# Differential attention in a hybrid decoder block: paired 64-row score matmuls, a position table added in the maximum pass, one exponent per row and map

## The chip, the cores and the metric

The kernel runs on one core of one Trainium2 chip. A core has TensorE (PE, with the weight loads listed as PEld), VectorE (DVE), ScalarE (ACT), GpSimd (POOL) and SyncE (SP), which issues most DMAs. Each runs its own queue in order, and they meet at semaphores. The metric is the device time of one execution in microseconds (us).

## What is computed

One decoder block over 2048 tokens of width 1024: gated linear attention beside differential attention, a memory cross-attention, and a mixture of experts. The change is in the differential attention: 4 heads, two maps per head with 64 query and key features each, value width 128.

```python
scale = dqk ** -0.5
def block(args):                      # 128 queries
    qb, t0 = args
    t = t0 + jnp.arange(Q_BLOCK)
    dist = (t[:, None] - pos[None, :]).astype(jnp.float32)
    s = jnp.einsum('bhmqd,bhmkd->bhmqk', qb, k).astype(jnp.float32) * scale
    s = s - slopes[None, :, None, None, None] * dist
    s = jnp.where(dist >= 0, s, -jnp.inf)
    p = jax.nn.softmax(s, axis=-1)
    attn = p[:, :, 0] - lam * p[:, :, 1]
    return jnp.einsum('bhqk,bhkd->bhqd', attn.astype(v.dtype), v)
```

The slopes of the four heads are 1/4, 1/16, 1/64 and 1/256. A norm over the 128 outputs of a query follows.

## The kernel before

`diff_phase` runs four heads one after the other. A head has two parts.

The **projection** (`project`, L998): 12 jobs of 512 columns, queries and keys in turn and then values, into the four banks of `sps`. ScalarE copies each job out (`qa`, `ka`, `v`), and DVE computes what the rounding to the matmul's 32-bit format left over. Scores need about full precision, so each of the two maps has four operand tiles: `qa` and `ka` hold the rounded part twice or the rounded part and the remainder, in rows 0 to 63 and 64 to 127, and `qb` and `kb` hold the missing product and, in rows 64 and 65, two ramps that give the position term.

The **sweep** goes over 16 rows of 128 queries. Row i has `chunks(i)` chunks of up to 512 keys: 1 for rows 0 to 3, 2 for rows 4 to 7, 3, then 4, in all 40, of which 28 are 512 wide. For each row, map and chunk (`score`, L1019) PE makes one 128-row and one 66-row matmul, and on the diagonal a mask matmul first. DVE takes the maximum of that chunk (`maximum`, L909), and ScalarE reads the bank again for the exponent against the chunk's own maximum (`exps`, L835). When a row is done, `row_maxima` and `factors` give the factors between chunk maxima and row maximum, `weights` (L919) the sums and mixing weights, ScalarE rescales the first map (`scale`, L831), and DVE adds the second one (`join`, L935). Then PE transposes the joined chunk, 128 keys at a time (`turn`, L1033), ScalarE copies it to `aT` (`copy`), and PE multiplies it by the values (`weigh`, L1041), one chunk behind the transposes. `square`, four small GpSimd steps (L797 to L800) and `finish` (L945) are the norm.

The order is written out by hand. `steps(i)` gives the scores of row i in the order map, chunk, with the turns of rows i-2 and i-1 between them, the first own turn three scores in:

```python
score = [("S", m, k) for m in range(2) for k in range(chunks(i))] if i < NT else []
n = len(score)
old = [(x + 1, ("T", i - 2, chunks(i - 2) - late(i - 2) + x)) for x in range(late(i - 2))]
own = chunks(i - 1) - late(i - 1) if i >= 1 else 0
lead = 3
new = [(lead + -(-j * (n - lead) // own), ("T", i - 1, j)) for j in range(own)]
```

DVE goes through the same list, but does a join of row i-1 after nearly each maximum from the row's start, so that it runs ahead of the turns. A score waits until the exponent has emptied its bank, four banks back. There are two row buffers `pr`, and the heads are a loop in each queue.

Of the kernel before, what the change touches and what calls it, by code (L numbers as in the profile page):

```python
# [21 lines left out]
F32 = mybir.dt.float32  # L22
F32R = mybir.dt.float32r
# [633 lines left out]
def diff_phase(nc, c, hT, wd, w_ok, w_in, gain, lambdas, mixed):  # L657

    W = 512
    BANKS = 4

# [3 lines left out]
    def first(i):  # L671
        return sum(chunks(j) for j in range(i))

    def scaled_first(i):
        return sum(chunks(j) for j in range(i) if chunks(j) > 1)

    def late(i):


        return chunks(i) // 2 if 0 <= i < NT - 1 else 0  # L680

    def steps(i):


        score = [("S", m, k) for m in range(2) for k in range(chunks(i))] if i < NT else []
        n = len(score)
        old = [(x + 1, ("T", i - 2, chunks(i - 2) - late(i - 2) + x)) for x in range(late(i - 2))]
        own = chunks(i - 1) - late(i - 1) if i >= 1 else 0
        lead = 3
        new = [(lead + -(-j * (n - lead) // own), ("T", i - 1, j)) for j in range(own)]  # L690
        turns, out = [(min(n, at), what) for at, what in old + new], []
        for x in range(n + 1):
            out += [what for at, what in turns if at == x]
            out += score[x:x + 1]
        return out

# [3 lines left out]
    ALL = first(NT)  # L700
    assert (2 * ALL) % BANKS == 0 and ALL % 4 == 0
    SCALED = scaled_first(NT)
    MANY = sum(chunks(i) > 1 for i in range(NT))

    jobs = [(w, g) for g in range(4) for w in "qk"] + [("v", g) for g in range(4)]
    QK = 8
    hi_rows = [slice(0, 64), slice(64, 128)]
    lo_rows = [slice(64, 128), slice(0, 64)]

    with ExitStack() as ctx:  # L710
        sb, ps, sem = alloc(nc, ctx, "diff")
        qa = [sb(f"qa{m}", [P, SEQ], F32R) for m in range(2)]
        ka = [sb(f"ka{m}", [P, SEQ], F32R) for m in range(2)]
        qb = [sb(f"qb{m}", [P, SEQ], F32R) for m in range(2)]
        kb = [sb(f"kb{m}", [P, SEQ], F32R) for m in range(2)]
        v = sb("v", [P, NT, DV])
        pr = [[sb(f"pr{u}{m}", [P, SEQ]) for m in range(2)] for u in range(2)]
        aT = sb("aT", [P, 4, 4, P])
        qmul, kmul = sb("qmul", [P, 1]), sb("kmul", [P, 1])
# [3 lines left out]
        nmx = [sb(f"nmx{u}", [P, 2, 4]) for u in range(2)]  # L723
        ntop = [sb(f"ntop{u}", [P, 2]) for u in range(2)]
        ls = [sb(f"ls{u}", [P, 2, 4]) for u in range(2)]
        e = [sb(f"e{u}", [P, 2, 4]) for u in range(2)]
        le, w1 = sb("le", [P, 2, 4]), sb("w1", [P, 4])
        l = [sb(f"l{u}", [P, 2]) for u in range(2)]
        r = [sb(f"r{u}", [P, 2]) for u in range(2)]
        mixw = [sb(f"mixw{u}", [P, 1]) for u in range(2)]  # L730
# [6 lines left out]
        small_in, ramps, lam_ok, lexp_ok, set_dve, set_pool = (sem(n) for n in (  # L737
            "small_in", "ramps", "lam_ok", "lexp_ok", "set_dve", "set_pool"))
        proj_mm, hi_out, lo_out, alibi_ok = sem("proj_mm"), sem("hi_out"), sem("lo_out"), sem("alibi_ok")
        top_ok, e_ok, scaled = sem("top_ok"), sem("e_ok"), sem("scaled")  # L740
        score_mm, max_ok, exp_ok, joined = sem("score_mm"), sem("max_ok"), sem("exp_ok"), sem("joined")
# [4 lines left out]

        def done(h, per, n):

            return h * per + n + 1

        with nc.Block() as block:
            @block.sync
            def _(sp):
                sp.dma_start(gdb[:], gain.partition_broadcast(P)).then_inc(small_in, 16)
                for n, vec in enumerate(lambdas):
                    sp.dma_start(lam[:, n, :], vec.partition_broadcast(P)).then_inc(small_in, 16)
                def store(h, i):
                    sp.wait_ge(finished, done(h, NT, i + 1))
                    sp.dma_start(mixed[i * P:(i + 1) * P, bass.ds(h * DV + GLA_V, DV)], fin[i % 2][:]).then_inc(stored[i % 2], 16)

                with sp.Fori(0, HEADS - 1) as h:
                    sp.wait_ge(proj_mm, done(h, len(jobs), len(jobs)))
                    load_head(sp, w_in, wd, h + 1, w_ok)
                    for i in range(NT):
                        store(h, i)
                for i in range(NT):
                    store(HEADS - 1, i)
                for u in range(2):
                    sp.wait_ge(stored[u], 16 * HEADS * NT // 2)

            @block.gpsimd
            def _(pool):
                o = Order(pool, pool_step)
                pool.sem_inc(alibi_ok, 1)
                pool.sem_inc(scale_ok, 1)
                o(pool.memset(part[:], 1.0 / DV))
                two = slice(64, 66)

                ramps_of = [(pr[m][0][two, :], qb[m][two, :], -1, 0) for m in range(2)]
                ramps_of += [(pr[m][1][two, :], kb[m][two, :], 1, 1) for m in range(2)]  # L780
                for x, _, sign, _ in ramps_of:
                    o(pool.iota(x, [[sign, SEQ]], base=0, channel_multiplier=0, allow_small_or_imprecise_dtypes=True))
                pool.memset(qmul[two, :], 1.0)
                o(pool.memset(kmul[two, :], 1.0))
                rows = [(x, SEQ, row, 1.0) for x, _, _, row in ramps_of]
                for x, n, row, fill in rows + [(qmul[two, :], 1, 1, 0.25), (kmul[two, :], 1, 0, 0.25)]:
                    o(pool.affine_select(out=x, in_=x, compare_op=ALU.not_equal, fill=fill, base=-row,
                                         pattern=[[0, n]], channel_multiplier=1))
                for x, y, _, _ in ramps_of:
                    o(pool.tensor_copy(y, x))  # L790
                START = o.n

                def scale(h, i, u):

                    pool.wait_ge(sq_ok, done(h, NT, i + 1))
# [4 lines left out]
                    pool.tensor_tensor(out[:], d[:], r[u][:, 0:1], ALU.mult).then_inc(scale_ok, 1)  # L800

                with pool.Fori(0, HEADS) as h:
                    o.at(START + h * (3 * NT + 4))

                    pool.wait_ge(proj_mm, done(h, len(jobs), 1))
                    pool.wait_ge(scale_ok, done(h, NT, 0))
                    for m in range(2):
                        o(pool.tensor_tensor(qb[m][two, :], qb[m][two, :].bitcast(F32), qmul[two, :].to_broadcast([2, SEQ]), ALU.mult))
                        o(pool.tensor_tensor(kb[m][two, :], kb[m][two, :].bitcast(F32), kmul[two, :].to_broadcast([2, SEQ]), ALU.mult))
                    pool.sem_inc(alibi_ok, 1)  # L810
                    for i in range(NT):
                        scale(h, i, i % 2)

            @block.scalar
            def _(act):
                for s in (hi_out, exp_ok, e_ok, scaled, a_out, sq_ok):
                    act.sem_inc(s, 1)  # L817
# [3 lines left out]
                def factors(h, i):  # L821

                    u, c = i % 2, chunks(i)
                    act.wait_ge(top_ok, done(h, MANY, i - NT + MANY + 1))
                    act.wait_ge(exp_ok, done(h, 2 * ALL, 2 * first(i + 1)))
                    for m in range(2):
                        last = act.activation(e[u][:, m, 0:c], nmx[u][:, m, 0:c], ACT.Exp, scale=-1.0, bias=ntop[u][:, m:m + 1])
                    last.then_inc(e_ok, 1)
                    act.wait_ge(e_ok, done(h, MANY, i - NT + MANY + 1))

                def scale(h, i, k):  # L831
                    u, cols = i % 2, slice(k * W, k * W + width(i, k))
                    act.activation(pr[u][0][:, cols], pr[u][0][:, cols], ACT.Copy, scale=e[u][:, 0, k:k + 1]).then_inc(scaled, 1)

                def exps(h, i, m, k):  # L835
                    u, s, w = i % 2, 2 * first(i) + m * chunks(i) + k, width(i, k)
                    act.wait_ge(max_ok, done(h, 2 * ALL, s + 1))
                    if m == 0 and i >= 2:
                        act.wait_ge(turned, done(h, ALL, first(i - 2) + min(k + 1, chunks(i - 2))))
                    elif m == k == 0:  # L840
                        act.wait_ge(turned, done(h, ALL, 0))
                    act.activation(pr[u][m][:, k * W:k * W + w], sps[:, s % BANKS, 0:w], ACT.Exp,  # L842
# [1502 lines left out]
```

## Time and profile before

| | us |
|---|---|
| median of 3 runs | 3216.88 (3215.03 to 3218.94) |
| profiled execution | 3215.92 |
| its span | 3214.2 |
| linear attention and what is ahead of it | 0 to 561 |
| differential attention, four heads | 561 to 1424 |
| the rest (output projection, cross-attention, experts) | 1424 to 3214 |

Times in rows are from the span's start. "Busy" leaves out waits. A matmul's recorded duration contains its way through the array, so the spacing of starts tells what one costs in a row of them. In a timeline row the first number is the start, the second the time from the start of the first to the end of the last of the merged instructions, and in brackets stands the idle time before them and what ended it. Rows of stretches give the length of the stretch, then for PE, PEld, DVE, ACT and POOL the busy us and in brackets the instructions, then PEclk, the DMA share and GB/s. PEclk is the clock granted to PE as a share of 2.4 GHz; it has two levels, 1.0 and 0.5.

### The profile page before, as it was taken

How to read it: one execution, taken by the hardware profiler on the slowest of the kernel's cores; microseconds unless marked ns; L12 is line 12 of the kernel's file. 1: busy time of each engine (PE TensorE's matmuls, PEld its weight loads, DVE VectorE, ACT ScalarE, POOL GpSimd, SP SyncE). 2: the span in 40 equal slices, each digit the busy share in tenths (PEclk: the TensorE clock that was granted, in tenths of full speed). 3: DMA queues.
4: the chain of work that ended last, by engine and by line, in shares of the span. 5: the costliest groups of instructions: out<-in, count | busy, mean ns of one | idle time of the engine just before them, and what ended most of it. 6: DMA issues, size and time to landing. Idle time of an engine off the chain costs nothing. (4 is left out here: it accounts for less than half of the span.)

```text
span 3214.2 us, 42033 instructions
## 1 busy us (share of the span) xinstructions
PE 2723.3 (85%) x13264; PEld 2083.6 (65%) x13264; DVE 1274.3 (40%) x2109; ACT 1105.7 (34%) x2387; POOL 378.6 (12%) x658
## 2 busy tenths in 40 slices
PE   5499998978979889779977799999499999999910
PEld 3166665665665765668866488887478888888710
DVE  2323323165273471662101233333445454544445
ACT  4211111276384482671012222222044443443321
POOL 1011111412012011100000000000000000000034
PEclk7799998989899899889989799999599999999955
DMA  5000000010000000023343112221356565456167
GB/s 185 20 7 10 13 10 14 2 28 7 22 9 5 25 9 2 8 91 118 137 131 92 60 70 79 79 79 67 111 183 236 194 230 193 173 206 215 73 246 250
DMA packets 145624, 296.58 MB, mean 92 GB/s; under 512 B 14928, under 2 KB 60256, under 8 KB 145504
## 3 DMA queue, kind: packets, MB, share of 16 engines
q1 hardware_dynamic: 125056, 220.67, 20.0%
q0 software_dynamic: 11376, 41.42, 3.7%
q10 hardware_dynamic: 9072, 33.03, 2.6%
q8 instruction: 57, 0.93, 0.1%
q14 instruction: 63, 0.52, 0.1%
HBM read 228.51 MB, written 66.58 MB: 92 GB/s over the span
## 5 line engine op out<-in xcount | busy, mean ns | idle before, releaser
L912 DVE TENSOR_REDUCE diff_nmx<-diff_sps 128x1 f32<-128x512 f32 (+3 forms) x320 | 188.5, 606 | 178.8 <-PE diff_sps L1030 178.2
L2111 PE MATMUL exp_gups<-exp_wh,exp_xT 128*128 128x512 f32 x624 | 251.1, 402 | 4.7 <-DVE exp_wl L2064 3.5
L2113 PE MATMUL exp_gups<-exp_wh,exp_xT 128*128 128x512 f32 x624 | 247.7, 397 | 0.0
L2112 PE MATMUL exp_gups<-exp_wl,exp_xT 128*128 128x512 f32 x624 | 247.7, 397 | 0.0
L2064 DVE TENSOR_TENSOR exp_wl<-raw,exp_wh 128x1024 fp32r<-128x1024 f32 x192 | 220.9, 1220 | 40.4 <-ACT exp_wh L2014 38.4
L1015 PE MATMUL diff_sps<-hT,wd 128*128 128x512 f32 x512 | 222.6, 597 | 16.6 <-ACTq L817 8.5
L842 ACT ACTIVATE diff_pr<-diff_sps,diff_nmx 128x512 f32<-128x512 f32 (+3 forms) x320 | 198.0, 623 | 80.2 <-DVE diff_nmx L912 77.6
L1048 PE MATMUL diff_ops<-diff_v,diff_aT 128*128 128x128 f32 x1088 | 169.4, 301 | 34.7 <-ACT diff_aT L849 34.6
L2014 ACT ACTIVATE exp_wh<-raw 128x1024 fp32r<-128x1024 f32 x192 | 185.6, 1053 | 22.2 <-issue 22.1
L1210 PE MATMUL cross_sc<-wqk,cross_hT 128*128 128x512 f32 x768 | 186.6, 403 | 2.0 <-DVE cross_hT L1570 2.0
L1015 PEld LDWEIGHTS diff_sps<-hT,wd 128*128 128x128 f32 x512 | 97.6, 191 | 139.1 <-issue 130.3
L1210 PE MATMUL cross_acc<-wvo,cross_pT 128*128 128x512 f32 x768 | 184.5, 399 | 0.0
L1048 PEld LDWEIGHTS diff_ops<-diff_v,diff_aT 128*128 128x128 f32 x1088 | 151.0, 212 | 46.9 <-ACT diff_aT L849 31.1
L1210 PEld LDWEIGHTS cross_sc<-wqk,cross_hT 128*128 128x128 f32 x768 | 146.2, 192 | 36.3 <-DVE cross_hT L1570 2.4
L1210 PE MATMUL out_acc<-out_w,out_oT 128*128 128x512 f32 x720 | 166.9, 391 | 0.0
L1210 PEld LDWEIGHTS cross_acc<-wvo,cross_pT 128*128 128x128 f32 x768 | 144.6, 190 | 33.2
L1038 PE MATMUL diff_tps<-all_ident,diff_pr 128*128 128x128 f32 x544 | 98.7, 301 | 72.4 <-DVE diff_pr L942 72.4
L582 PE MATMUL gla_vps<-gla_w_vr,gla_hs 128*128 128x512 f32 x256 | 114.2, 599 | 44.9 <-POOL gla_hs L434 44.9
L1029 PE MATMUL diff_sps<-diff_ka,diff_qa 128*128 128x512 f32 (+3 forms) x320 | 150.5, 474 | 1.5 <-ACT diff_pr L842 1.5
L1210 PEld LDWEIGHTS out_acc<-out_w,out_oT 128*128 128x128 f32 x720 | 134.1, 188 | 27.2
L1038 PEld LDWEIGHTS diff_tps<-all_ident,diff_pr 128*128 128x128 f32 x544 | 71.6, 154 | 106.7 <-DVE diff_pr L942 87.7
L2111 PEld LDWEIGHTS exp_gups<-exp_wh,exp_xT 128*128 128x128 f32 x624 | 118.0, 189 | 32.0 <-DVE exp_wl L2064 3.9
(318 smaller groups left out, 4811.4 us busy)
## 6 DMA issues: line engine op xcount, KB each, us to landing
raw<-in_w_e_gate SPq DMA_DIRECT2D x16, 2048.0 KB, 10.6
raw<-in_w_e_up SPq DMA_DIRECT2D x16, 2048.0 KB, 16.7
raw<-in_w_e_down SPq DMA_DIRECT2D x16, 2048.0 KB, 7.6
ys<-exp_y ACTq DMA_DIRECT2D x47, 512.0 KB, 4.9
norm_xin<-in_x SPq DMA_DIRECT2D x16, 512.0 KB, 3.4
out_mixin<-mixed SPq DMA_DIRECT2D x16, 512.0 KB, 5.1
out_xin<-in_x SPq DMA_DIRECT2D x16, 512.0 KB, 4.6
x<-out_x2t SPq DMA_DIRECT2D x16, 512.0 KB, 3.0
```

Source lines behind the costliest of these rows:

```text
L842: act.activation(pr[u][m][:, k * W:k * W + w], sps[:, s % BANKS, 0:w], ACT.Exp, bias=nmx[u][:, m, k:k + 1], accum_out=ls[u][:, m, k:k + 1] ...
L912: dve.tensor_reduce(nmx[i % 2][:, m, k:k + 1], sps[:, s % BANKS, 0:width(i, k)], AX, ALU.max, negate=True).then_inc(max_ok, 1)
L1015: last = pe.matmul(bank, wd[:, k, "qk".index(what), :], hT[:, k, g * W:(g + 1) * W], start=(k == 0), stop=(k == KC - 1))
L1029: pe.matmul(bank, qa[m][:, queries], ka[m][:, keys], start=not diag, stop=False, skip_group_check=diag)
L1038: last = pe.transpose(tps[:, g % 2, b, :], pr[i % 2][0][:, k * W + b * P:k * W + (b + 1) * P], c.ident[:])
L1048: last = pe.matmul(ops[:, i % 2, 0:DV], aT[:, g % 4, b, :], v[:, t, :], start=(t == 0), stop=(t == i))
L1210: last = pe.matmul(dst, left[:, a, k, :], right[:, b, k, cols], start=(n == 0), stop=(n == len(passes) - 1))
L2014: act.activation(wh[:, cols], raw[:, cols], ACT.Copy).then_inc(s[name], 1)
L2064: dve.tensor_tensor(wl[:, cols], raw[:, cols], wh[:, cols].bitcast(F32), ALU.subtract).then_inc(s[name], 1)
L2111: pe.matmul(dst, left[:, 0, k, :], wh[:, cols], start=first, stop=False)
L2112: pe.matmul(dst, left[:, 0, k, :], wl[:, cols], start=False, stop=False)
L2113: return pe.matmul(dst, left[:, 1, k, :], wh[:, cols], start=False, stop=last)
```

## The change

The operands are two full-height tiles per side: `qh`, `kh` with the rounded parts and `ql`, `kl` with the remainders, map 0 in rows 0 to 63 and map 1 in rows 64 to 127. A chunk's scores for both maps are six 64-row matmuls, in the order high-high, high-low, low-high, each for map 0 and then map 1, into two banks; a pair of banks is one chunk, and there are two pairs. The ramps and the mask matmul are gone. GpSimd builds a table of distance times slope with the mask in it (`tab`), and multiplies it by 1/16 for later heads.

On DVE `maximum` becomes `bias`: one instruction adds the table to the scores, writes the sum to `pr` in SBUF, and keeps the running minimum of the negated scores over the row's chunks. ScalarE makes one exponent per row and map, in place, up to 2048 columns. `row_maxima`, `factors` and `scale` are gone. There are three row buffers, and turns are of row i-2:

```diff
-        score = [("S", m, k) for m in range(2) for k in range(chunks(i))] if i < NT else []
...
+        for i in range(NT + 2):
+            s = chunks(i) if i < NT else 0
+            t = chunks(i - 2) if i >= 2 else 0
+            for x in range(max(s, t)):
+                if x < s:
+                    yield "S", h * NT + i, i, x
+                if x < t:
+                    yield "T", h * NT + i - 2, i - 2, x
...
+                def bias(h, n, i, k, m):
+                    w, at, cols = n % 3, BACK - P * i + W * k, slice(k * W, k * W + width(i, k))
+                    dve.tensor_tensor_reduce(pr[w][m][:, cols], sps[:, 2 * ((first(n) + k) % 2) + m, 0:width(i, k)],
+                                             tab[h % 2][:, at:at + width(i, k)], -1.0,
+                                             nmx[w][:, m, k - 1:k] if k else -NEG, ALU.add, ALU.min,
+                                             nmx[w][:, m, k:k + 1]).then_inc(biased, 1)
...
+                    for what, n, i, k in steps(h):
+                        if what == "S":
+                            if k == 0 and i >= 4:
+                                finish(n - 4)
+                            if k == 0 and n >= 3:
+                                dve.wait_ge(turned, first(n - 2))
+                            dve.wait_ge(score_mm, first(n) + k + 1)
+                            if k:
+                                dve.wait_ge(biased, 2 * (first(n) + k))
+                            for m in range(2):
+                                bias(h, n, i, k, m)
+                        else:
+                            if k == 0:
+                                if i >= NT - 2:
+                                    finish(n - 2)
+                                weights(n)
+                            join(n, i, k)
...
+                def score(n, i, k):
+                    p, w = first(n) + k, width(i, k)
+                    if p >= 2:
+                        pe.wait_ge(biased, 2 * (p - 1))
+                    queries, keys = slice(i * P, (i + 1) * P), slice(k * W, k * W + w)
+                    for x, (q, kk) in enumerate(((qh, kh), (qh, kl), (ql, kh))):
+                        for m in range(2):
+                            rows = slice(m * DQK, (m + 1) * DQK)
+                            last = pe.matmul(sps[:, 2 * (p % 2) + m, 0:w], q[rows, queries], kk[rows, keys],
+                                             start=(x == 0), stop=(x == 2))
+                    last.then_inc(score_mm, 1)
...
+                def turn(n, i, k):
+                    g = first(n) + k
+                    pe.wait_ge(joined, g + 1)
+                    if g >= 2:
+                        pe.wait_ge(a_out, g - 1)
```

ScalarE's new queue, per row: the exponent of map 0 of row n-1, two copies of row n-2, the exponent of map 1, the other copies, the square of row n-3.

```diff
+                def exps(n, i, m):
+                    w = n % 3
+                    act.wait_ge(biased, 2 * first(n + 1) - 1 + m)
+                    act.activation(pr[w][m][:, 0:(i + 1) * P], pr[w][m][:, 0:(i + 1) * P], ACT.Exp, scale=-1.0,
+                                   bias=nmx[w][:, m, chunks(i) - 1:chunks(i)], accum_out=l[w][:, m:m + 1]).then_inc(exp_ok, 1)
```

All queues are written out for the four heads instead of looping over them.

TensorE in the last rows of a head, before. `diff_sps` are scores, `diff_tps` transposes, `diff_ops` value products:

```order
322 L1038 MATMUL diff_tps<-all_ident,diff_pr 128x128 x4
323 L1048 MATMUL diff_ops<-diff_v,diff_aT 128x128 x2
...
325 L1029 MATMUL diff_sps<-diff_ka,diff_qa 128x512
326 L1030 MATMUL diff_sps<-diff_kb,diff_qb 128x512
...
328 L1029 MATMUL diff_sps<-diff_ka,diff_qa 128x512
329 L1030 MATMUL diff_sps<-diff_kb,diff_qb 128x512
...
331 L1038 MATMUL diff_tps<-all_ident,diff_pr 128x128 x4
333 L1048 MATMUL diff_ops<-diff_v,diff_aT 128x128 x4
```

TensorE at such rows, after:

```order
217 L931 MATMUL diff_tps<-all_ident,diff_pr 128x128 x4
218 L941 MATMUL diff_ops<-diff_v,diff_aT 128x128 x4
219 L921 MATMUL diff_sps<-diff_kh,diff_qh 128x512 x2
220 L921 MATMUL diff_sps<-diff_kl,diff_qh 128x512 x2
221 L921 MATMUL diff_sps<-diff_kh,diff_ql 128x512 x2
222 L931 MATMUL diff_tps<-all_ident,diff_pr 128x128 x4
223 L941 MATMUL diff_ops<-diff_v,diff_aT 128x128 x4
```

Before, two or more score groups of one map stand between two groups of transposes; now exactly one score group for both maps does.

VectorE in the last score row of a head, before. L912 is the maximum, L942 the join:

```order
336 L942 SCALAR_TENSOR_TENSOR diff_pr<-diff_pr,diff_w 128x512
337 L912 TENSOR_REDUCE diff_nmx<-diff_sps 128x1
338 L942 SCALAR_TENSOR_TENSOR diff_pr<-diff_pr,diff_w 128x512
339 L912 TENSOR_REDUCE diff_nmx<-diff_sps 128x1
340 L942 SCALAR_TENSOR_TENSOR diff_pr<-diff_pr,diff_w 128x512
341 L912 TENSOR_REDUCE diff_nmx<-diff_sps 128x1
342 L942 SCALAR_TENSOR_TENSOR diff_pr<-diff_pr,diff_w 128x384
343 L912 TENSOR_REDUCE diff_nmx<-diff_sps 128x1 x4
```

VectorE in one of the last rows, after. L841 is `bias` with the read of its accumulator, L855 the join, L863 the final product, which has moved to the row's start:

```order
293 L863 SCALAR_TENSOR_TENSOR diff_fin<-diff_ops,diff_f,diff_gd 128x128
294 L841 ISA diff_pr,diff_nmx<-diff_sps,diff_tab 128x512
295 L841 ISA diff_nmx 128x1
296 L841 ISA diff_pr,diff_nmx<-diff_sps,diff_tab 128x512
297 L841 ISA diff_nmx 128x1
298 L849 RECIPROCAL diff_r<-diff_l 128x2
299 L850 SCALAR_TENSOR_TENSOR diff_mixw<-diff_l,diff_neglam,diff_r 128x1
300 L855 SCALAR_TENSOR_TENSOR diff_pr<-diff_pr,diff_mixw 128x512
301 L841 ISA diff_pr,diff_nmx<-diff_sps,diff_tab,diff_nmx 128x512
```

Before, the joins of a row are done by its fourth maximum, with four maxima still to come; now each join stands between the bias passes of its own chunk number and of the next.

## Rows read from the trace of the kernel before

**Rows 1.** The page, busy us, share of the span, instructions.

```profile
PE 2723.3 (85%) x13264; PEld 2083.6 (65%) x13264; DVE 1274.3 (40%) x2109; ACT 1105.7 (34%) x2387; POOL 378.6 (12%) x658
```

**Rows 2.** Busy time in stretches: the first head's projection, then its sweep.

```profile
561.00:647.00 86.00, 85.56 (x384) 53.65 (x384) 13.57 (x23) 21.57 (x38) 37.00 (x20) 0.98 0.01 3
...
647.70:775.10 127.40, 100.49 (x600) 82.17 (x600) 89.00 (x219) 103.01 (x290) 17.46 (x60) 0.88 0.08 21
```

**Rows 3.** Busy time in stretches of one sweep, start and middle.

```profile
648.00:668.00 20.00, 14.90 (x61) 10.73 (x61) 10.73 (x32) 10.05 (x36) 3.17 (x11) 0.57 0.32 86
702.00:746.00 44.00, 34.92 (x232) 28.20 (x230) 34.79 (x83) 40.58 (x112) 5.29 (x19) 1.00 0.03 8
```

**Rows 4.** Groups by line and shape, 550 to 1420 us: busy us, mean ns.

```profile
L912 DVE TENSOR_REDUCE diff_nmx<-diff_sps 128x1 f32<-128x512 f32 x224 | 150.3, 686 | 42.8 <-PE diff_sps L1030 42.5
...
L942 DVE SCALAR_TENSOR_TENSOR diff_pr<-diff_pr,diff_w 128x512 f32<-128x512 f32 x108 | 80.6, 750 | 13.7 <-ACT diff_pr L833 8.2
L833 ACT ACTIVATE diff_pr<-diff_pr,diff_e 128x512 f32<-128x512 f32 x108 | 77.6, 718 | 1.6
...
L950 DVE SCALAR_TENSOR_TENSOR diff_fin<-diff_ops,diff_f,diff_gd 128x128 f32<-128x128 f32 x63 | 21.9, 348 | 30.6 <-POOL diff_f L800 29.4 <-issue 1.1
...
L930 DVE SCALAR_TENSOR_TENSOR diff_mixw<-diff_l,diff_neglam,diff_r 128x1 f32<-128x1 f32 x64 | 14.1, 220 | 2.2
...
L912 DVE TENSOR_REDUCE diff_nmx<-diff_sps 128x1 f32<-128x128 f32 x32 | 9.2, 286 | 112.8 <-PE diff_sps L1030 112.8
```

**Rows 5.** Line 900: ns min/median/max, first and last start.

```profile
L900 DVE CUSTOM_DVE_ANT_0 diff_lprod<-diff_lam x2: 224/225/226, 567.5 to 567.8; 128x64 f32<-128x64 f32 x2
L900 DVE DVE_READ_ACCUMULATOR2_ANT diff_lsum<- x2: 81/82/84, 567.7 to 568.0; 128x1 f32 x2
```

**Rows 6.** Timeline of TensorE at full clock: start us, us.

```profile
1376.49 0.48 PE L1029 MATMUL diff_sps<-diff_ka,diff_qa 128*128 128x512 f32 x1
1376.81 0.39 PE L1030 MATMUL diff_sps<-diff_kb,diff_qb 66*128 66x512 f32 x1
1377.04 0.39 PE L1029 MATMUL diff_sps<-diff_ka,diff_qa 128*128 128x512 f32 x1
...
1379.10 0.66 PE L1038 MATMUL diff_tps<-all_ident,diff_pr 128*128 128x128 f32 x4 [1.44 <-DVE diff_pr L942]
1379.60 1.06 PE L1048 MATMUL diff_ops<-diff_v,diff_aT 128*128 128x128 f32 x8
1380.49 0.22 PE L1027 MATMUL diff_sps<-all_maskb,all_identb 128*128 128x128 bf16 x1
```

**Rows 7.** Timeline of TensorE at half clock.

```profile
1299.82 0.78 PE L1029 MATMUL diff_sps<-diff_ka,diff_qa 128*128 128x512 f32 x1
1300.39 0.63 PE L1030 MATMUL diff_sps<-diff_kb,diff_qb 66*128 66x512 f32 x1
...
1308.00 1.11 PE L1038 MATMUL diff_tps<-all_ident,diff_pr 128*128 128x128 f32 x4 [1.32 <-DVE diff_pr L942]
1308.90 1.49 PE L1048 MATMUL diff_ops<-diff_v,diff_aT 128*128 128x128 f32 x6
1310.18 0.31 PE L1027 MATMUL diff_sps<-all_maskb,all_identb 128*128 128x128 bf16 x1
```

**Rows 8.** Timeline of TensorE in the linear attention stage.

```profile
538.77 0.72 PE L602 MATMUL gla_aps<-gla_qe,gla_ke 64*128 64x128 f32 x8
539.43 0.44 PE L607 MATMUL gla_ktps<-all_ident,gla_ks 128*128 128x128 f32 x2
```

**Rows 9.** Timeline, from a copy to the last GpSimd step of a row.

```profile
1372.26 0.59 ACT L849 ACTIVATE diff_aT<-diff_tps 128x512 f32<-128x512 f32 x1
...
1372.73 0.37 ACT L855 ACTIVATE diff_sq<-diff_ops,diff_r 128x128 f32<-128x128 f32 x1
...
1374.44 0.19 POOL L800 TENSOR_TENSOR diff_f<-diff_f,diff_r 128x1 f32<-128x1 f32 x1
```

**Rows 10.** Timeline of TensorE where the second head begins.

```profile
777.76 22.58 PE L1015 MATMUL diff_sps<-hT,wd 128*128 128x512 f32 x52 [2.67 <-issue]
```

More of the change, by code:

```diff
@@ L666, in diff_phase @@
     BANKS = 4
+    N = HEADS * NT
+    BACK = SEQ - P
     def chunks(i):
         return (i * P + P + W - 1) // W
[L671 to L682, printed above, removed]
-        score = [("S", m, k) for m in range(2) for k in range(chunks(i))] if i < NT else []
[L686 to L695, printed above, removed]
@@ L697, in width, with first @@
     def width(i, k):
         return min(W, (i + 1) * P - k * W)
[L700 to L703, printed above, removed]
+    def first(n):
+        return sum(chunks(j % NT) for j in range(n))
     jobs = [(w, g) for g in range(4) for w in "qk"] + [("v", g) for g in range(4)]
     QK = 8
-    hi_rows = [slice(0, 64), slice(64, 128)]
-    lo_rows = [slice(64, 128), slice(0, 64)]
+    J = len(jobs)
@@ L799, in scale @@
                     o(pool.tensor_tensor(d[:], b[:], c.half[:, 0:1], ALU.pow))
[L800 to L810, printed above, removed]
+                    pool.tensor_tensor(out[:], d[:], r[w][:, 0:1], ALU.mult).then_inc(scale_ok, 1)
@@ L831, in scale @@
[L831 to L842, printed above, removed]
-                                   bias=nmx[u][:, m, k:k + 1], accum_out=ls[u][:, m, k:k + 1]).then_inc(exp_ok, 1)
@@ L891, in _ @@
-                    square(h, NT - 1)
+                        elif what == "q":
+                            last = act.activation(qh[:, cols], bank, ACT.Copy, scale=DQK ** -0.5)
+                        else:
+                            last = act.activation(kh[:, cols], bank, ACT.Copy)
+                        last.then_inc(hi_out, 1)
+                    for i in range(NT + 2):
+                        n = h * NT + i
+                        turns = [(n - 2, i - 2, k) for k in range(chunks(i - 2))] if i >= 2 else []
+                        if 1 <= i <= NT:
+                            exps(n - 1, i - 1, 0)
+                        for where in turns[:2]:
+                            copy(*where)
+                        if 1 <= i <= NT:
+                            exps(n - 1, i - 1, 1)
+                        for where in turns[2:]:
+                            copy(*where)
+                        if i >= 3:
+                            square(n - 3)
@@ L935, in join @@
-                def join(h, i, k):
-                    u, cols = i % 2, slice(k * W, k * W + width(i, k))
-                    if chunks(i) > 1:
-                        dve.wait_ge(scaled, done(h, SCALED, scaled_first(i) + k + 1))
-                        by = w1[:, k:k + 1]
-                    else:
-                        by = mixw[u][:, 0:1]
-                    dve.scalar_tensor_tensor(out=pr[u][0][:, cols], in0=pr[u][1][:, cols], scalar=by,
-                                             in1=pr[u][0][:, cols], op0=ALU.mult, op1=ALU.add).then_inc(joined, 1)
@@ L1046, in weigh @@
                     for b in range(width(i, k) // P):
                         t = 4 * k + b
[L1048 removed]
+                        last = pe.matmul(ops[:, n % 2, 0:DV], aT[:, g % 4, b, :], v[:, t, :], start=(t == 0), stop=(t == i))
                     last.then_inc(pv_mm, 1)
[L1051 removed]
+                for h in range(HEADS):
                     project(h)
[L1053 to L1066 removed]
+                    pe.wait_ge(hi_out, (h + 1) * J)
+                    pe.wait_ge(lo_out, (h + 1) * QK)
+                    behind = []
+                    for what, n, i, k in steps(h):
+                        if what == "S":
+                            score(n, i, k)
+                        else:
+                            turn(n, i, k)
+                            behind.append((n, i, k))
+                            if len(behind) > 1:
+                                weigh(*behind.pop(0))
+                    for where in behind:
+                        weigh(*where)
```

292 lines of the change are left out of this document (86 added, 206 removed).

## The prediction

> **What bounds the kernel now.** The page first [rows 1]: TensorE (PE) is busy 85% of the span and VectorE and ScalarE 40% and 34%, but that is an average over stages. The change touches one of them, differential attention, so I went next to the busy time in stretches. Per head it has two parts: the projection (86 us, PE busy nearly all of it) and the attention sweep, 127.4 us from the first score matmul to the last value matmul in the first head, and the other three alike within 1 us [rows 2]. In a sweep no engine is full: ScalarE 103, PE 100, VectorE (DVE) 89 of 127.4 us. The reader is to see that three engines are each at 70 to 81%, so the sweep is set partly by ScalarE and partly by waits between in-order queues. The groups by line then give the durations [rows 4], and the timeline how PE and DVE hand over to each other [rows 6, 7]: PE idles 1.44 us ahead of a transpose group until DVE's join is done, but scores of the same row had been issued before it, so DVE meanwhile has maxima and joins to do. That slack comes from the order: the turns stand three scores behind, and the joins run ahead of them.
>
> The granted clock is the other thing to read. In projections it is 0.98 of full; over a sweep 0.88; in the first 20 us of a sweep 0.57, with PE busy 14.9 of 20 us; in the middle of the sweep 1.00, with PE busy 34.9 of 44 us [rows 2, 3].
>
> **What the change does to each engine's work**, per head (16 query rows, 40 chunks of up to 512 keys: 28 of 512 and four each of 128, 256 and 384; 136 tiles of 128, 17,408 key columns per map).
>
> ScalarE loses the rescaling at L833 (77.6 us in the four heads for the wide chunks alone, 19 a head [rows 4]), the factor exponents, and the fixed cost of 48 of 80 exponents. From 103 us it falls below 84 and stops mattering; the exponents of row n-1 run during row n, and are used in row n+1. GpSimd loses its work beside the projection (37 us in the first one [rows 2]), and gets a table built once, beside the first projection. Both are costed at nothing; the cover is a whole projection of 86 us.
>
> DVE: the maximum (0.686 us for 512 columns) becomes a fused add, minimum and write, a custom instruction plus an accumulator read. The trace has it only with 64 columns: 0.225 us plus 0.082 [rows 5]. DVE's slope is read from the maxima, (686-286)/384 = 1.04 ns a column [rows 4], so its fixed part is 0.225-0.067 = 0.158, and 512 columns take 0.69 + 0.08 = 0.77 us. Bounds: 0.69 (the read hidden) and 0.97 (the dearest 512-wide row, 0.750, and a small instruction of 0.220 in place of the read); I take the sum, since the read stands in a row of its own. All 80: 80 x 0.24 + 34,816 x 1.04 ns = 55.5 us. Joins (0.750 for 512 columns, fixed part 0.217): 40 x 0.217 + 18.1 = 26.8. Reciprocal and mixing weight (two small instructions, the dearer at 0.220) and final product (0.348), x16 with gaps of 0.05: 13.3. Sum 95.6 us.
>
> PE: value products and transposes stay. At full clock four transposes take 0.50 us to the next start and eight value matmuls 0.89 [rows 6]; at half clock 0.90, and 1.28 for six, so 0.213 each [rows 7]. The scores: three slots instead of two, if the two 64-row halves run side by side. At full clock the first slot takes 0.32, the next 0.23, and the last 0.39 to its end: 0.32+0.23+0.39 and 0.04 to DVE's start = about 1.0 us; at half clock 0.57+0.43+0.63+0.04 = 1.67 [rows 6, 7]. Whether they run side by side: in the linear attention stage eight 64-row matmuls take 0.72 us in all against 1.06 for eight of 128 rows [rows 8, 6], which less about 0.27 for the way through the array is 0.064 us apart instead of 0.113, so I take three slots; unpaired it is six. Narrow chunks I put at three quarters of that, an estimate: 0.75 and 1.2. Per head: transposes 136 x 0.125 with 40 waits of 0.05 = 19, values 272 x 0.111 = 30, scores 28 x 1.0 + 12 x 0.75 = 37: 86 us at full clock. At half clock 136 x 0.225 + 2 = 32.6, 272 x 0.213 = 57.9, 28 x 1.67 + 12 x 1.2 = 61.2: 152 us.
>
> The Trainium skill (TensorEngine Tiling (Array Packing), section Tiling Modes) says that a change of tiling mode drains TensorE, and the new order changes it twice a chunk. In the linear attention stage 0.66 us pass from the first of the eight 64-row matmuls to the first transpose after them [rows 8], so a drain there is 0.1 to 0.2 us. By the rule 40 score groups a head would cost 16 to 32 us over the kernel more than my sum; I left it out.
>
> **The order is the term that decides.** Both new queues follow one list: S(x), T(x), S(x+1), T(x+1). On DVE that is two bias passes of chunk x, then the join of chunk x of row n-2. On PE it is the scores of x, the transposes of x, which wait for that join, the value matmuls of x-1, and only then the scores of x+1. So the next bias pass has nothing to read until PE has done transposes, values and scores, all of which stand behind the join in PE's own queue; and PE has nothing to do while DVE is at bias and join. The four score banks don't help, since it is queue order and not a bank that holds the scores back. The two engines take turns, and their times add: a full chunk at full clock is DVE 2 x 0.77 + 0.75 = 2.3 and PE 0.05 + 0.50 + 0.89 + 1.0 = 2.44, together 4.7 us; at half clock 2.3 + 4.3 = 6.6.
>
> Per head the sum is 95.6 + 86 = 182 at full clock, 248 at half. Off that: in 8 of the 40 score steps (a row has more chunks than the row two before it) no turn stands between two scores, which hides one score group each, and the joins of the last two rows lie behind PE: about 12 (full) and 16 (half). On top: finish(n-4) now stands ahead of a row's first bias pass and needs, after the last transposes (0.66), a copy (0.47 to the square's start), the square and four GpSimd steps (1.90 from its start to their end) and its own 0.35 [rows 6, 9]: at full clock some 3.5 us with the handovers, against the 2.4 of PE's part, +1.1 in 14 rows = 15; at half clock it is mostly hidden, 3. So 185 us at full clock, 235 at half.
>
> Which clock? At full clock PE would be busy 2.4 of 4.7 us (51%), at half clock 4.3 of 6.6 (65%). The rows with full clock had PE busy 79%, those with half clock 75% [rows 3]; both of mine lie nearer to the latter, and below. But PE's stretches without a gap get longer, and the clock came back inside sweeps before. I take three quarters of the work at half clock: 0.75 x 235 + 0.25 x 185 = 222.5 us a head. Bounds are 185 and 235.
>
> **Sum.** 4 x (222.5 - 127.4) = +380. The loops are unrolled, so the gap of 2.67 us at each of three loop ends [rows 10] goes: -8. Projections stay (PE-bound, 85.6 of 86 us [rows 2]). 3215.9 for the profiled execution (span 3214.2; 1.0 under the median of the three) + 372 = 3588 us.
>
> **Rivals.**
> 1. Turn-taking, but the clock stays full: 4 x (185 - 127.4) - 8 = +222, 3438 us. For it: long unbroken PE stretches. Against: the start of each sweep, at 0.57 with PE busier than it will be. 14%.
> 2. The pairing isn't there, six slots: 3 more slots of 0.23 (full) or 0.43 (half) in 28 chunks, 0.15 or 0.28 (estimates) in 12: 25 or 46 us a head, 41 mixed, +163: 3751. With all at half clock 3822. For it: the stage that shows 64-row matmuls has another data type in two passes, so its spacing may be something else. 22%.
> 3. No turn-taking, faster: if the scores of x+1 got onto PE before it waits for the join, DVE alone would bound at 95.6 us plus some 8 of start and end, 104: 4 x (104 - 127.4) - 8 = -102, 3114 us. It decides at the place where PE waits for the join: only scores issued ahead of that wait can feed DVE. The order of instructions speaks against it, except in the 8 steps. The Trainium skill (the same page, section PSUM Bottleneck) says that tiling speeds up TensorE but not the emptying of PSUM, which may become the bottleneck; by that rule this would be the case that comes out, at 3114. DVE's work per head does exceed PE's at full clock, 96 against 86, but nothing in the trace says that they overlap. 4%.
>
> **Chances and range.** Forecast (3500 to 3650) 58%, rival 1 14%, rival 2 22%, rival 3 4%, others 2%. The range 3420 to 3760 takes in rival 1, the bounds of the clock (3638 at all half) and rival 2 at its mixed clock; outside are 3114, 3822 and a bias pass at 0.97 us on top of rival 2. A measurement of this kernel tells about 0.2% from no change; faster by more than that 4%, within 1%, slower 95%.
>
> **What would show it.** In the changed trace: DVE idle ahead of a bias pass for about 2.4 or 4.3 us, released by the score matmul, in some 32 steps a head; PE idle about 2.3 us ahead of the first transpose of each chunk, released by the join; a sweep of about 222 us with DVE busy near 96, ScalarE below 84; granted clock about 0.6 in sweeps; score matmuls starting in pairs, three slots of 0.23 or 0.43 us; the bias pass at 0.69 + 0.08. Wrong it would be if DVE were busy without gaps through a row, if the clock stood at 1.0, or if pairs started a full slot apart.

## The result, and the profile after

The changed kernel takes 3545.23 us (median of 4, 3541.81 to 3561.99), against 3217.91 for the kernel before (4 runs). The ratio is 1.102, interval 1.098 to 1.106: 327 us slower. The profiled execution is the longest of the four, 3561.99 us with a span of 3560.3.

The page of the changed kernel, with busy us, share and instructions; then its busy time in stretches, for the sweep of the first and of the second head (columns as in [rows 2]):

```profile
PE 2868.6 (81%) x13456; PEld 2173.3 (61%) x13456; DVE 1227.0 (34%) x2189; ACT 899.0 (25%) x1667; POOL 320.8 (9%) x632
```

```profile
649.60:866.00 216.40, 137.07 (x649) 105.56 (x650) 82.64 (x246) 65.12 (x134) 16.28 (x59) 0.59 0.05 12
950.00:1166.20 216.20, 136.73 (x648) 105.22 (x649) 82.51 (x246) 65.31 (x135) 16.08 (x59) 0.59 0.04 12
```

The line to set beside these is the sweep in [rows 2]. The first sweep takes 216.4 us where it took 127.4, which is 89 more. All four take 865 us instead of 513 (the last one before took 130.1), which is 352 more, and the rest of the span gives 6 back. A usual execution is a little shorter than this longest one: the run "Unpaired by order" below, which turned out to do the same work in the same time, has sweeps of 211 to 214 us. VectorE and ScalarE did get less to do (89 to 83 us, 103 to 65). TensorE's busy time rose from 100 to 137, although the mask and ramp work is gone, because the granted clock fell from 0.88 to 0.59: in the run with the join first below, the same matmuls at 0.95 keep it busy for 87. VectorE's and TensorE's busy times add to 219.7, and the sweep is 216.4: that sum points to what happened, and the next views show that the two engines take turns.

Who waited for whom in the four sweeps, in the changed kernel: total us, times, longest.

```profile
DVE diff_pr L841 <- PE diff_sps L921: 498.6, 128, 28.6
PEld diff_tps L931 <- DVE diff_pr L855: 402.3, 136, 4.2
PE diff_tps L931 <- DVE diff_pr L855: 315.7, 136, 3.5
DVE diff_fin L863 <- POOL diff_f L755: 147.9, 50, 7.3
```

One turn of a full chunk, in the second head. First TensorE's timeline, then VectorE's of the same stretch:

```profile
1132.25 1.11 PE L931 MATMUL diff_tps<-all_ident,diff_pr 128*128 128x128 f32 x4 [2.19 <-DVE diff_pr L855]
1133.16 1.91 PE L941 MATMUL diff_ops<-diff_v,diff_aT 128*128 128x128 f32 x8
1135.00 0.79 PE L921 MATMUL diff_sps<-diff_kh,diff_qh 64*128 64x512 f32 x2
1135.60 0.63 PE L921 MATMUL diff_sps<-diff_kl,diff_qh 64*128 64x512 f32 x2
1136.03 0.62 PE L921 MATMUL diff_sps<-diff_kh,diff_ql 64*128 64x512 f32 x2
1138.85 1.12 PE L931 MATMUL diff_tps<-all_ident,diff_pr 128*128 128x128 f32 x4 [2.19 <-DVE diff_pr L855]
```

```profile
1136.70 0.75 DVE L841 CUSTOM_DVE_ANT_0 diff_pr<-diff_sps,diff_tab,diff_nmx 128x512 f32<-128x512 f32 x1 [4.50 <-PE diff_sps L921]
1137.37 0.08 DVE L841 DVE_READ_ACCUMULATOR2_ANT diff_nmx<- 128x1 f32 x1
1137.37 0.74 DVE L841 CUSTOM_DVE_ANT_0 diff_pr<-diff_sps,diff_tab,diff_nmx 128x512 f32<-128x512 f32 x1
1138.05 0.08 DVE L841 DVE_READ_ACCUMULATOR2_ANT diff_nmx<- 128x1 f32 x1
1138.05 0.74 DVE L855 SCALAR_TENSOR_TENSOR diff_pr<-diff_pr,diff_mixw 128x512 f32<-128x512 f32 x1
```

The reader is to follow the brackets. VectorE stood idle 4.50 us until the scores were done at 1136.65; its two bias passes and the join end at 1138.79; TensorE stood idle 2.19 us until that join, and only then begins transposes, values and the next scores. From one transpose group to the next it is 6.60 us.

### The profile page after: what moved, and what is told of

It reads as the page before. It is cut to its first block and busy times, and to the rows that moved or that the text cites. A ratio compares the mean times of both kernels' runs of the same rounds, so it can differ in the third digit from the quotient of the medians.

```text
span 3560.3 us, 39448 instructions
## 1 busy us (share of the span) xinstructions
PE 2868.6 (81%) x13456; PEld 2173.3 (61%) x13456; DVE 1227.0 (34%) x2189; ACT 899.0 (25%) x1667; POOL 320.8 (9%) x632
## 5 line engine op out<-in xcount | busy, mean ns | idle before, releaser
L931 PE MATMUL diff_tps<-all_ident,diff_pr 128*128 128x128 f32 x544 | 136.8, 387 | 315.7 <-DVE diff_pr L855 315.7
L931 PEld LDWEIGHTS diff_tps<-all_ident,diff_pr 128*128 128x128 f32 x544 | 84.6, 190 | 402.3 <-DVE diff_pr L855 402.3
L841 DVE CUSTOM_DVE_ANT_0 diff_pr<-diff_sps,diff_tab,diff_nmx 128x512 f32<-128x512 f32 (+2 forms) x192 | 117.3, 649 | 360.6 <-PE diff_sps L921 360.6
L941 PE MATMUL diff_ops<-diff_v,diff_aT 128*128 128x128 f32 x1088 | 235.3, 384 | 0.0
L780 ACT ACTIVATE diff_aT<-diff_tps 128x512 f32<-128x512 f32 (+3 forms) x160 | 85.3, 533 | 567.7 <-PE diff_tps L931 567.7
L941 PEld LDWEIGHTS diff_ops<-diff_v,diff_aT 128*128 128x128 f32 x1088 | 220.6, 296 | 0.0
L909 PEld LDWEIGHTS diff_sps<-hT,wd 128*128 128x128 f32 x512 | 98.0, 192 | 130.1 <-issue 130.1
L772 ACT ACTIVATE diff_pr<-diff_pr,diff_nmx 128x128 f32<-128x128 f32 (+15 forms) x128 | 152.9, 1195 | 33.5 <-DVE diff_nmx L841 33.5
```

Of the source, the lines that this page charges most:

```text
L772: act.activation(pr[w][m][:, 0:(i + 1) * P], pr[w][m][:, 0:(i + 1) * P], ACT.Exp, scale=-1.0, bias=nmx[w][:, m, chunks(i) - 1:chunks(i)], ...
L841: dve.tensor_tensor_reduce(pr[w][m][:, cols], sps[:, 2 * ((first(n) + k) % 2) + m, 0:width(i, k)], tab[h % 2][:, at:at + width(i, k)], -1. ...
L909: last = pe.matmul(bank, wd[:, k, "qk".index(what), :], hT[:, k, g * W:(g + 1) * W], start=(k == 0), stop=(k == KC - 1))
L931: last = pe.transpose(tps[:, g % 2, b, :], pr[n % 3][0][:, k * W + b * P:k * W + (b + 1) * P], c.ident[:])
L941: last = pe.matmul(ops[:, n % 2, 0:DV], aT[:, g % 4, b, :], v[:, t, :], start=(t == 0), stop=(t == i))
```

## Experiments

All of them are edits of the changed kernel. The first five go at the three suspects: the order, the pairing and the clock.

**Scores ahead.** TensorE's list has each score group ahead of the transposes that stood before it:

```diff
+    def ahead(h):
+        out = list(steps(h))
+        x = 0
+        while x + 1 < len(out):
+            if out[x][0] == "T" and out[x + 1][0] == "S":
+                out[x], out[x + 1] = out[x + 1], out[x]
+                x += 1
+            x += 1
+        return out
...
-                    for what, n, i, k in steps(h):
+                    for what, n, i, k in ahead(h):
```

> TensorE's queue alone is re-ordered: the scores of the next chunk stand ahead of the transposes that wait for VectorE's join; VectorE, ScalarE and all work are as in the changed kernel. Turn-taking theory: the time that VectorE waits for scores (498.6 us in the profile of the changed kernel) all but goes, TensorE is busy enough to stay near full clock, a sweep falls from 216 us to about 110 to 125, the kernel to 3130 to 3200, below the kernel before. Rival (the work itself is dearer: the fused pass, the six matmuls, the lost clock): the order changes little, 3450 to 3550.

3307.09 us, ratio to the kernel before 1.028 (1.027 to 1.030). The order alone is worth 238 us with all the work unchanged, which the rival excludes. But it is 107 us above the top of the range that was expected. The waits of VectorE in this kernel say where:

```profile
DVE diff_fin L874 <- POOL diff_f L766: 239.2, 64, 7.2
DVE diff_pr L852 <- PE diff_sps L932: 156.7, 49, 28.6
```

The wait for scores has fallen from 498.6 to 156.7 us, of which some 115 are the four projections, and a new one has taken the first place: the final product at a row's start, behind the norm's chain. That is the prediction's finish term, which the turn-taking had mostly hidden.

**Join first.** The other half of the same pair of queues, and only that: on VectorE the join of chunk number x stands ahead of the bias passes with number x.

```diff
+    def joins_first(h):
...
+            for x in range(max(s, t)):
+                if x < t:
+                    yield "T", h * NT + i - 2, i - 2, x
+                if x < s:
+                    yield "S", h * NT + i, i, x
...
-                    for what, n, i, k in steps(h):
+                    for what, n, i, k in joins_first(h):
```

> VectorE's queue alone is re-ordered: the join of a chunk stands ahead of the bias passes with the same number; TensorE's queue is the changed kernel's. Turn-taking theory: the transposes of x then wait only for a join that runs while TensorE is at the scores of x, and the bias passes of x run beside transposes and values, so the waits go as with the scores ahead: 3120 to 3200. If it is only the place of the scores in TensorE's queue that matters and not the taking of turns, this changes nothing: 3545.

3144.70 us, ratio 0.978 (0.976 to 0.979): faster than the kernel before, with the change's work and one list re-ordered. 400 us hang on whether the join stands behind or ahead of two bias passes. Its first sweep, by stretches, and a turn at full clock on TensorE:

```profile
647.40:757.50 110.10, 87.47 (x649) 68.25 (x650) 81.56 (x246) 64.75 (x134) 19.00 (x59) 0.95 0.09 24
```

```profile
703.92 0.66 PE L942 MATMUL diff_tps<-all_ident,diff_pr 128*128 128x128 f32 x4 [0.50 <-DVE diff_pr L866]
704.41 0.61 PE L952 MATMUL diff_ops<-diff_v,diff_aT 128*128 128x128 f32 x4
704.95 0.50 PE L932 MATMUL diff_sps<-diff_kh,diff_qh 64*128 64x512 f32 x2
705.29 0.39 PE L932 MATMUL diff_sps<-diff_kl,diff_qh 64*128 64x512 f32 x2
705.52 0.40 PE L932 MATMUL diff_sps<-diff_kh,diff_ql 64*128 64x512 f32 x2
706.23 0.66 PE L942 MATMUL diff_tps<-all_ident,diff_pr 128*128 128x128 f32 x4 [0.31 <-DVE diff_pr L866]
```

VectorE 82 and TensorE 87 us now lie in a sweep of 110, so they overlap, and the clock is at 0.95 for it.

**Unpaired by order.** The two loops of `score` are exchanged, so that the queue holds three matmuls of map 0 and then three of map 1.

```diff
-                    for x, (q, kk) in enumerate(((qh, kh), (qh, kl), (ql, kh))):
-                        for m in range(2):
+                    for m in range(2):
+                        for x, (q, kk) in enumerate(((qh, kh), (qh, kl), (ql, kh))):
```

> The six score matmuls of a chunk go map 0 three times, then map 1 three times, so that neighbours use the same 64 rows and the same bank. Pairing theory: up to three more slots of 0.23 us (full clock) or 0.43 us (half clock) a wide chunk, in turn-taking all on the path: +25 to +46 us a head, 3640 to 3730. If the pairs did not run side by side, no change: 3545.

3548.48 us against 3545.23: no change. By the expectation as written that would mean that there are no pairs. The timeline of this kernel says otherwise:

```profile
1605.42 0.80 PE L921 MATMUL diff_sps<-diff_kh,diff_qh 64*128 64x512 f32 x2
1606.02 0.63 PE L921 MATMUL diff_sps<-diff_kl,diff_qh 64*128 64x512 f32 x2
1606.44 0.63 PE L921 MATMUL diff_sps<-diff_kh,diff_ql 64*128 64x512 f32 x2
```

The queue holds high-high, high-low, low-high of map 0 and then the same of map 1, but they start as pairs of one kind, as if the queue still held them in turn. So this edit did not take the pairing away, and its test had to be made in another way.

**Same rows.** Both maps read rows 0 to 63; everything else is the changed kernel.

```diff
-                            rows = slice(m * DQK, (m + 1) * DQK)
+                            rows = slice(0, DQK)
```

> The changed kernel, but the matmuls of map 1 read rows 0 to 63 too, so its scores are those of map 0's features (the computation is changed in that part); number, width and order of matmuls and banks are the same. The run before this one showed that the queue order of the two halves doesn't matter (the starts were still in pairs), so the pairing was not taken away there. Pairing theory: now the six matmuls need six slots, +25 us a head at full clock and +46 at half: 3640 to 3730. Rival: 64-row matmuls are cheaper by themselves, whichever rows they use: 3545.

3689.81 us, ratio 1.146 (1.143 to 1.148), 145 us over the changed kernel. The same three merged rows show six slots of 0.43 us:

```profile
1405.30 1.22 PE L921 MATMUL diff_sps<-diff_kh,diff_qh 64*128 64x512 f32 x2
1406.32 1.05 PE L921 MATMUL diff_sps<-diff_kl,diff_qh 64*128 64x512 f32 x2
1407.18 1.05 PE L921 MATMUL diff_sps<-diff_kh,diff_ql 64*128 64x512 f32 x2
```

The pairing is real, and it comes from the different rows.

Its price is more than these 145 us. The changed scores give other values, and what comes behind the last sweep makes fewer matmuls (6896 instead of 7040) and is 22 us shorter; presumably other experts are chosen, which is not shown. First the changed kernel behind its last sweep, then this run's first sweep and what is behind its last one:

```profile
1767.20:3560.20 1793.00, 1515.99 (x7040) 1235.95 (x7040) 697.03 (x885) 503.27 (x852) 144.40 (x255) 0.91 0.42 148
```

```profile
649.40:902.90 253.50, 176.43 (x649) 138.75 (x650) 82.84 (x246) 64.96 (x134) 16.43 (x59) 0.58 0.04 10
1916.70:3687.20 1770.50, 1487.01 (x6896) 1211.96 (x6896) 696.62 (x885) 503.10 (x852) 144.92 (x255) 0.90 0.43 150
```

The sweep is 37 us longer than the one of 216.4 us, and 41 longer than that of the unpaired run (212.8). By the medians it is 145 and 22, or 42 us a head.

**Filler.** Ahead of a wait for the join, eight matmuls that nobody reads, into the free pair of banks:

```diff
+                    if spare is not None:
+                        pe.wait_ge(biased, 2 * spare)
+                        for _ in range(8):
+                            pe.matmul(sps[:, 2 * ((spare + 1) % 2), :], c.identr[:], kh[:, 0:W], start=True, stop=True)
                     pe.wait_ge(joined, g + 1)
```

> Eight idle 128x512 matmuls (identity times keys) into the free pair of score banks before each wait for a join that follows a score group; they compute nothing that is used. They take 1.7 us at full clock, less than the 2.05 us that VectorE has bias passes and join to do, and 3.4 us at half clock. Clock theory: TensorE stays at full clock in the sweeps (granted clock 1.0 instead of 0.6), and the kernel falls by the half-clock part, to 3400 to 3470, though it does more work. Rival: the clock matters little or doesn't come back, and the fillers at half clock delay each chunk by some 1.3 us: 3650 to 3720.

3424.70 us, ratio 1.064 (1.063 to 1.066): 1024 matmuls more, and 120 us less. The first sweep, and a turn with the filler (L930) in it:

```profile
649.30:830.90 181.60, 155.84 (x905) 116.51 (x905) 82.08 (x246) 64.94 (x134) 16.27 (x59) 0.95 0.06 15
```

```profile
782.83 0.66 PE L935 MATMUL diff_tps<-all_ident,diff_pr 128*128 128x128 f32 x4
783.33 1.06 PE L945 MATMUL diff_ops<-diff_v,diff_aT 128*128 128x128 f32 x8
784.31 0.50 PE L921 MATMUL diff_sps<-diff_kh,diff_qh 64*128 64x512 f32 x2
...
785.21 2.14 PE L930 MATMUL diff_sps<-diff_kh,all_identr 128*128 128x512 f32 x8
787.47 0.66 PE L935 MATMUL diff_tps<-all_ident,diff_pr 128*128 128x128 f32 x4
```

The turn is still whole, 4.64 us, but at full clock, and the filler ends 0.12 us before the transposes begin. So the loss of 327 us splits: with the clock at 0.95 it is about 207, with the clock at 0.59 it is 327. The clock's part is itself a consequence of taking turns, since with the join first it isn't there either.

The other five are about what the order leaves.

**Finish late.** In the changed kernel, and in the two re-ordered ones, the final product of row n-4 goes from ahead of the first bias pass of a row to ahead of the second:

```diff
-                            if k == 0 and i >= 4:
+                            if k == 1 and i >= 4:
                                 finish(n - 4)
```

> The changed kernel with only the final product moved to ahead of the second bias pass. With turn-taking the first scores of a row come about when the norm's chain ends, so the prediction put this chain at 3 us a head at half clock and 15 at full clock: 3490 to 3535. If the 149 us that VectorE waits ahead of the final product in the changed kernel were a cost of their own: 3400.

3525.26 us, 20 less, 5 us a head: with turn-taking the chain costs little, though VectorE is recorded as waiting 148 us for it. That wait falls to 66 us in this run, but the waits for scores rise from 499 to 546: more than half of the time only changes its name.

> Scores ahead in TensorE's queue, and the final product moved to ahead of the second bias pass. In the run with the scores ahead alone VectorE waited 239 us for GpSimd's last step ahead of the final product, and little for scores. Norm-chain theory: this wait is why that run gained 240 us and not 400; moved, most of it goes and TensorE's clock comes back with it: 3120 to 3180. Rival (the lost clock or the bank wait kept it slow): 3280 to 3307.

3194.92 us, ratio 0.992 (0.989 to 0.994), 112 less than with the scores ahead alone, and 15 above the range that was expected. There the chain was the main limit.

> Join ahead of the bias passes, and also the final product of row n-4 moved on VectorE from ahead of the row's first bias pass to ahead of its second. Norm-chain theory: with join first VectorE still waits 73 us for GpSimd's last step ahead of the final product; moved back by a chunk that wait goes, so 3144 falls by 40 to 70, to 3075 to 3105. Rival: the scores come no sooner and the wait only changes its name: 3135 to 3145.

3124.13 us, ratio 0.970 (0.968 to 0.972), 21 less than join first alone and not 40 to 70. Of the 72.7 us of wait for the chain in 36 instances, 58.7 stay, in 16. The trace shows where: four in each head, all in the last 20 us of its sweep or just behind it, where only turns are left and no bias passes stand between the final products.

**Both.** Join first, scores ahead and finish late, that is, the edits of three kernels above together:

> Join first on VectorE, scores one chunk ahead on TensorE, final product before the second bias pass. If VectorE's 150 us of waits for scores in the run without the scores ahead are due to their place in the queue, 20 to 50 us go: 3075 to 3105. If TensorE is the bound there (it is at full clock and waits for joins only 70 us, mostly at the ends of heads), nothing is won: 3115 to 3130.

3095.05 us, ratio 0.962 (0.961 to 0.963): 3.8% faster than the kernel before and 450 us faster than the changed one. Inside the sweeps VectorE no longer waits for scores at all; the four waits left are those through the projections. The sweep and the wait:

```profile
648.10:747.10 99.00, 87.38 (x648) 69.25 (x649) 80.07 (x246) 63.95 (x135) 20.15 (x59) 0.95 0.10 26
```

```profile
DVE diff_pr L863 <- PE diff_sps L943: 114.5, 4, 28.6
```

**Pairing in the dense order.** Join first, finish late, and both maps from rows 0 to 63, again edits from above together:

> Join first and final product late, and the matmuls of map 1 read rows 0 to 63 (map 1's scores are then those of map 0's features, a changed computation), so that six matmuls take six slots. With turn-taking the lost pairing cost 145 us, 36 a head. If TensorE is the bound once the engines overlap, the three slots of 0.23 us at full clock cost 25 us a head: 3210 to 3230. If VectorE is the bound and TensorE has slack, less: 3130 to 3170.

3231.92 us (10 runs, 3201.96 to 3267.23, a wider spread than any other run here), ratio 1.004 (1.002 to 1.007). That is 108 us above the same order with pairs. The part behind the last sweep is again some 22 us shorter (1771.0 us), so the price of the lost pairs is about 130, or 33 us a head. In the profiled execution, the shortest of the ten, it is 25 a head. Without the pairing the change in its good order would have won nothing; and TensorE, not only VectorE, is close to the bound there.

## Why the prediction was right, point by point

The forecast was 3588, and 3545 was measured: +372 forecast, +327 measured.

**Taking turns.** As forecast: a full chunk at half clock 6.6 us, measured 6.60, though that close only because two errors cancel (VectorE's part was put at 2.3 us and is 2.1, TensorE's with the handovers at 4.3 and is 4.5); at full clock 4.7, measured 4.64 in the filler run; a sweep 222.5 against 216.4. Both one-sided re-orderings undo it, by 238 and 400 us, which is what turn-taking demands and what dearer work would not. The waits have the two releasers that were named, in 128 instances (four of them, 28.6 us each, lie across the projections) and 136.

**The clock.** Three quarters of the work at half clock was a judgement from two rows. Measured is a granted clock of 0.59 over a sweep, that is 18% of the time at full clock and 82% at half; the forecast's three quarters of the work come to 79% of its time (176 of 222.5 us). The forecast for full clock only, 185 us a sweep and 3438 us, is near what the filler gave, at a clock of 0.95: 181.6 and 3424.70.

**The pairing.** Three slots, as taken from the linear attention stage [rows 8]. The price of losing it was put at 41 us a head in the mix; measured 37 to 42.

**The bias pass** is the term that was mis-sized. The prediction added the accumulator read to the pass, 0.69 + 0.08 = 0.77 us. Measured, the read lies inside the next instruction's start: passes follow each other by 0.61 us where the minimum starts anew (1600.27 to 1600.88) and by 0.67 where it is carried from the chunk before (1136.70 to 1137.37). The lower bound of 0.69 was already too high, because the recorded duration of an instruction on VectorE reaches past the start of the next. VectorE's sum was 95.6 us a head, its busy time is 82.6. The 56 wide passes make 7 of these 13 us; the joins, also priced by their recorded durations, the narrow passes and the small instructions share the rest. The sweep was forecast only 6 us too long (9 to 11 against the sweeps of the unpaired run), so some of the 13 us were made up elsewhere, which is luck: by the clock, which was at half for a little more of the sweep than assumed, and by the change of tiling mode below (18 us over four heads).

```profile
1600.27 0.68 DVE L841 CUSTOM_DVE_ANT_0 diff_pr<-diff_sps,diff_tab 128x512 f32<-128x512 f32 x1
1600.88 0.08 DVE L841 DVE_READ_ACCUMULATOR2_ANT diff_nmx<- 128x1 f32 x1
1600.88 0.69 DVE L841 CUSTOM_DVE_ANT_0 diff_pr<-diff_sps,diff_tab 128x512 f32<-128x512 f32 x1
```

**The norm's chain**, 3 us a head at half clock and 15 at full: taking it off the row's start gave 5 a head in the changed kernel. The prediction did not say that it would become the limit once the order was mended; the run with the scores ahead showed that, at 28 us a head (112 over four).

**The change of tiling mode.** The sum left it out. In the turn above, eight value matmuls are followed by scores after 1.84 us, where eight times 0.213 is 1.70: 0.14 us. The prediction counted 40 such places a head, but in 8 of the 40 steps scores follow scores, so it is 128 times 0.14, or 18 us. The kernel before has 128-row scores behind the same value products at half clock:

```profile
1303.24 1.06 PE L1048 MATMUL diff_ops<-diff_v,diff_aT 128*128 128x128 f32 x4
1303.96 0.77 PE L1029 MATMUL diff_sps<-diff_ka,diff_qa 128*128 128x512 f32 x1
```

There the scores begin 0.72 us after the first of four, where four times 0.213 is 0.85. So the extra time comes with the 64-row matmuls and not with the first weight load of a score group. The Trainium skill (TensorEngine Tiling (Array Packing), section Tiling Modes) says that changing the tiling mode drains TensorE, for which the prediction had estimated 16 to 32 us. The trace agrees that the change costs time; that the cost is a drain is not shown.

**Rivals.** The full clock was 120 us away and had to be forced; unpaired is excluded by the starts and by the same-rows run; engines that overlap without further ado is excluded by the turn, but its time, 104 us a sweep and 3114, is near what the mended orders reached: 110 us and 3145 with the join first alone, 99 us and 3095 with all three edits.

**Gap at the loop ends.** 8 us forecast. From the last value product of a head to the first score of the next it was 87.3 us and is 84.2, three times 3.1 or 9 us. The idle 2.67 us of [rows 10] are gone:

```profile
864.04 2.01 PE L941 MATMUL diff_ops<-diff_v,diff_aT 128*128 128x128 f32 x16
865.89 4.46 PE L909 MATMUL diff_sps<-hT,wd 128*128 128x512 f32 x10
```

**The base.** The prediction took four sweeps of 127.4 us, alike within 1 us. The fourth takes 130.1, so its base was 3 us too short.

## What to carry to other kernels

Two in-order queues that go through one list, each waiting for what the other has just done, can add their times although buffers lie between them (here two pairs of banks and three row buffers; other numbers were not tried); check for each wait whether the work that feeds the waited-for engine stands ahead of that wait in the waiting engine's queue. Here it was mended on either side by moving one step by one place, for 240 to 400 us. And an engine that takes turns can lose its clock too, so that a fault of order costs more than the idle time that it shows.

## What the runs showed of the hardware that was not expected

Matmuls of different row halves do not keep the order of the queue. The queue of the unpaired run, one chunk of it, as the program has it:

```
201 L921 MATMUL diff_sps<-diff_kh,diff_qh 128x512
202 L921 MATMUL diff_sps<-diff_kl,diff_qh 128x512
203 L921 MATMUL diff_sps<-diff_kh,diff_ql 128x512
204 L921 MATMUL diff_sps<-diff_kh,diff_qh 128x512
205 L921 MATMUL diff_sps<-diff_kl,diff_qh 128x512
206 L921 MATMUL diff_sps<-diff_kh,diff_ql 128x512
```

Rows 201 to 203 are of map 0, 204 to 206 of map 1, and on the chip 201 and 204 begin together, as the merged rows above show by their length of 0.80 us for two. The Trainium skill (TensorE: Matmul & The Clock Gate, section Part 3: Packing small matmuls) says that matmuls start and end in the order of the program. The trace differs: here 204 starts before 202. In 158 of the 160 groups of this run the last instruction of the queue was also the last to start; in the other two it started 2 and 6 ns ahead of another one. So that a semaphore on the last one is good in general is not shown.

Filler matmuls that compute nothing made the changed kernel 120 us faster: with them the granted clock in the first sweep is 0.95 instead of 0.59.
